# Third mixer of a transformer kernel: S5 inputs ahead of the key latents, tap blocks turned in one tile, recurrences begun in the projection, S5 outputs ahead of the attention

### Which function is being tuned?

```python
def odd_mixer(h, pos, w_in, ...):
    u, c_q, c_kv, k_rope = split_cols(h @ w_in, ODD_SIZES)
    y_c = s5_group(u, ...)
    y_d = mla_group(c_q, c_kv, k_rope, pos, ...)
    return jnp.concatenate([y_c, y_d], axis=-1) @ w_out

def s5_group(u, lam_re, lam_im, log_step, b_re, b_im, c_re, c_im, d_skip, w_glu, b_glu):
    ...
    bu = jnp.einsum('bsgh,gph->bsgp', ug.astype(jnp.complex64), b_bar)
    a_el = jnp.broadcast_to(a_bar, bu.shape)
    _, state = lax.associative_scan(s5_combine, (a_el, bu), axis=1)
    ...
    y = jnp.real(jnp.einsum('bsgp,ghp->bsgh', state, cm)) + d_skip.astype(F32).reshape(S5_GROUPS, S5_GROUP) * ug
    y = jax.nn.gelu(y.reshape(bsz, s, S5_WIDTH))
    y = y * jax.nn.sigmoid(y @ w_glu.astype(F32) + b_glu.astype(F32))
    return y.astype(u.dtype)

def mla_group(c_q, c_kv, k_rope, pos, q_norm, w_uq, kv_norm, w_ukv):
    q = (rms_norm_2(c_q, q_norm) @ w_uq).reshape(bsz, s, MLA_HEADS, MLA_NOPE + MLA_ROPE)
    q_nope, q_rot = q[..., :MLA_NOPE], rope(q[..., MLA_NOPE:], pos)
    kv = (rms_norm_2(c_kv, kv_norm) @ w_ukv).reshape(bsz, s, MLA_HEADS, MLA_NOPE + MLA_V)
    ...
```

### Which lines change?

The columns of `od_in` are put in another order (query latents, half of `u`, key latents, the other half, rotary key), so the S5 inputs of the first two groups come ahead of the key latents. The eight turns of tap blocks, two between each pair of tiles before, run within tile 4. The tables of groups 0 and 1 are made in the down projection ahead of the mixer (`first_tables`), the spread of the tap weights (`BW`) and the cast of the positions move from DVE to ACT. DVE begins groups 0 and 1 within the projection, between its tiles, in buffers of their own, and ends all four groups and three of four GELU splits ahead of the first attention maximum. On PE, S5 outputs 2 and 3, three regroupings, key tiles 1 to 3 and the second half of the values leave the attention loop and stand ahead of it; the fill of its steps is dealt anew. The arithmetic is the same.

```diff
-        od_slot = lambda t: t + 4 if t < 6 else t - 6
+        od_slot = (4, 5, 6, 0, 1, 7, 8, 2, 3, 9)
+        U_TILE = (3, 4, 7, 8)
+        U_BANK = (7, 6, 4, 5)
...
-        S5X = [h_tile(6), h_tile(7)]
-        S5G = [h_tile(8), h_tile(9)]
-        S5H = [[h_tile(10 + 2 * i), h_tile(11 + 2 * i)] for i in range(2)]
...
+        S5X = [SG, SG, [h_tile(6), h_tile(7)], [h_tile(6), h_tile(7)]]
+        S5G = [[area(24240, S), area(24752, S)]] * 2 + [[h_tile(8), h_tile(9)]] * 2
+        S5H = [[area(26288, S), area(26800, S)], [h_tile(12), h_tile(13)], [h_tile(10), h_tile(11)],
...
-        MLA_FILL = (3, 3, 2, 2, 5, 6, 5, 0, 4, 4, 4, 4, 4, 4, 4, 4)
-        DONE_MLA = steps_done([(("uk", 1), 2), (("uk", 2), 2), (("uk", 3), 2), (("uv", 1), 4)]
-                              + [(tile, 4) for tile in tiles_of("glu") + tiles_of("out3a")], MLA_FILL, 16)
+        MLA_FILL = (0, 2) + (3,) * 10 + (4,) * 4
+        DONE_MLA = steps_done([(tile, 4) for tile in tiles_of("glu") + tiles_of("out3a")], MLA_FILL, 16)
...
-                mm.then_inc(s_s5t, 1)
+            def turns_b():
+
+                for i, b in enumerate((0, 4, 1, 5, 2, 6, 3, 7)):
+                    if i >= 2:
+                        pe.wait_ge(s_s5w, i - 1)
+                    for q in range(4):
+                        n = 4 * b + q
+                        mm = nc.tensor.transpose(ps[:, 5 + i % 2, P * q:P * q + P], BW[:, n // 16, n % 16, :], con("ident"))
+                    mm.then_inc(s_s5t, 1)
+                    yield
             def regroup_in(m):
-                pe.wait_ge(s_od, 7 + m)
+                pe.wait_ge(s_od, U_TILE[m] + 1)
+                if m == 0:
+                    pe.wait_ge(s_rr, NORM["mix3"] + 1)
                 if m == 1:
-                    pe.wait_ge(s_rr, NORM["ckv"] + 1)
...
-            turn_b(1)
-            turn_b(2)
-            turn_b(5)
-            turn_b(6)
-            tile("od_in", 7, HX)
-            turn_b(7)
-            norm_cols("ckv")
-            tile("od_in", 8, HX)
-            norm_spread("ckv")
-            regroup_in(0)
-            regroup_in(1)
-
             def inputs_of(s):
-                if s >= 2:
-                    pe.wait_ge(s_buf, s - 1)
-                pe.wait_ge(s_gs, s + 1)
...
+            for _ in zip(units(("od_in", 4), HX), turns_b()):
+                pass
             pe.wait_ge(s_s5w, 8)
+            norm_cols("cq")
+            regroup_in(0)
+            tile("od_in", 5, HX)
+            regroup_in(1)
             inputs_of(0)
+            norm_spread("cq")
+            tile("od_in", 6, HX)
+            tile("od_in", 7, HX)
+            inputs_of(1)
+            tile("od_in", 8, HX)
+            regroup_in(2)
             tile("od_in", 9, HX)
-            regroup_in(2)
+            regroup_in(3)
+            pe.wait_ge(s_buf, 2)
+            norm_cols("ckv")
             pe.wait_ge(s_mq, 3)
             tile("uq", 0, QC)
-            regroup_in(3)
+            inputs_of(2)
+            norm_spread("ckv")
             rotate_mla(0)
             tile("uq", 1, QC)
-            pe.wait_ge(s_gs, 4)
-            inputs_of(1)
             tile("uq", 2, QC)
             rotate_mla(1)
+            inputs_of(3)
             tile("uq", 3, QC)
             rotate_mla(2)
+            pe.wait_ge(s_s5c, 2)
+            outputs_of(0)
             tile("uq", 4, QC)
             tile("uq", 5, QC)
-            pe.wait_ge(s_s5c, 2)
-            outputs_of(0)
-            inputs_of(2)
+            outputs_of(1)
             pe.wait_ge(s_mq, 5)
             tile("uk", 0, KC)
             for _ in token_units(("uv", 0), KC):
                 pass
-            outputs_of(1)
-            inputs_of(3)
             regroup(0)
+            outputs_of(2)
+            tile("uk", 1, KC)
+            regroup(1)
+            tile("uk", 2, KC)
+            outputs_of(3)
+            tile("uk", 3, KC)
+            regroup(2)
             pe.wait_ge(s_roped, 16 + 3)
             mla_scores(0)
-            outputs_of(2)
-            regroup(1)
+            for _ in token_units(("uv", 1), KC):
+                pass
+            regroup(3)
             def mla_values(pair):
                 pe.wait_ge(s_pt, 32 + 4 * pair + 4)
@@ -1227,9 +1237,6 @@
                 mm.then_inc(s_dv, 1)
             def fill_mla():
-                for t in (1, 2, 3):
-                    yield from units(("uk", t), KC)
-                yield from token_units(("uv", 1), KC)
                 pe.wait_ge(s_yg, 4)
                 for t in range(4):
                     yield from units(("glu", t), YG)
@@ -1243,10 +1250,6 @@
                 pair, i = divmod(s, 4)
                 n = MLA_FILL[s]
                 run(fill, n // 2)
-                if s == 1:
-                    outputs_of(3)
-                if s == 2:
-                    regroup(3)
                 pe.wait_ge(s_pn, 32 + s + 1)
                 if s:
...
                 mm.then_inc(s_tr, 1)
                 if s + 2 < 16:
                     mla_scores(s + 2)
-                if s == 0:
-                    regroup(2)
                 run(fill, n - n // 2)
...
+                if t == 1:
+                    act.wait_ge(s_s5p, 2)
+                    turns(0)
+                    turns(1)
+                if t == 3:
+                    sines(0)
+                    sines(1)
+
+            ffn(2, "mix3", s5_scales, first_tables)
+
...
+            for half in range(2):
+                rows = slice(64 * half, 64 * half + 64)
+                for c in range(2):
+                    spread = nc.scalar.copy(BW[rows, c].rearrange("p t (j h n) -> p t j h n", j=TAPS, h=2)[:, :, :, half, :],
+                                            BB[rows, c])
+            spread.then_inc(s_s5b, 1)
...
+            act.wait_ge(s_pos, 32)
+            nc.scalar.copy(ANGM2, POSM.bitcast(I32)).then_inc(s_posf, 1)
...
                 act.wait_ge(s_regrouped, m + 1)
-                nc.scalar.copy(UU[:, 4 * m:4 * m + 4, :], four(ps[:, 6 + m % 2, :])).then_inc(s_gs, 1)
+                nc.scalar.copy(UU[:, 4 * m:4 * m + 4, :], four(ps[:, U_BANK[m], :])).then_inc(s_gs, 1)
             def square_od(n, k, t):
                 act.wait_ge(s_od, t + 1)
-                square(n, k, OD[:, 4 + t, :])
-
-            turns(0)
-            turns(1)
+                square(n, k, OD[:, od_slot[t], :])
+
+            turns(2)
+            turns(3)
             hi_to(last_panel("od_in", 3) + 4)
             for k in range(3):
                 square_od("cq", k, k)
-            copy_b(0)
-            turns(2)
             hi_to(last_panel("od_in", 4) + 4)
-            copy_b(1)
...
+            copy_in(1)
             hi_to(last_panel("od_in", 6) + 4)
-            copy_b(5)
-            copy_b(6)
-            hi_to(last_panel("od_in", 7) + 4)
-            copy_b(7)
-            root("ckv")
+            square_od("ckv", 1, 6)
             act.wait_ge(s_ang, 2)
             link(A_(SINM, ANGM, ACT.Sin))
             A_(COSM, ANGM, ACT.Sin, scale=0.5).then_inc(s_sin, 1)
-            sines(0)
+            hi_to(last_panel("od_in", 7) + 4)
             hi_to(last_panel("od_in", 8) + 4)
-            copy_in(0)
-            copy_in(1)
-            sines(1)
-            hi_to(last_panel("od_in") + 5)
             copy_in(2)
+            hi_to(last_panel("od_in") + 4)
+            copy_in(3)
+            root("ckv")
...
             act.wait_ge(gemm_done, last_panel("od_in") + 1)
+            hi_to(last_panel("od_in") + 5)
             sines(2)
             latent("uq", 0)
-            copy_in(3)
             latent("uq", 1)
             sines(3)
-            for t in range(2, 6):
-                latent("uq", t)
+            act.wait_ge(s_h2, 2)
+            latent("uq", 2)
+            latent("uq", 3)
             gelu(0)
+            latent("uq", 4)
+            latent("uq", 5)
+            gelu(1)
             latent("uk", 0)
             values(0)
-            gelu(1)
+            hi_to(last_panel("uv", 0) + 5)
             halve(0)
             gelu(2)
+            latent("uk", 1)
             halve(1)
+            latent("uk", 2)
+            gelu(3)
+            latent("uk", 3)
+            halve(2)
             nc.scalar.preload_act_table_set("exp_and_others")
-            hi_to(last_panel("uv", 0) + 5)
             def mla_exponentials(s):
...
                         act.sem_inc(s_gsig, 1)
             mla_exponentials(0)
+            values(1)
+            hi_to(last_panel("uv", 1) + 5)
+            halve(3)
             for s in range(16):
                 pair, i = divmod(s, 4)
                 beside_mla(s - 1)
                 if s < 15:
                     mla_exponentials(s + 1)
-                if s == 1:
-                    halve(2)
-                    gelu(3)
-                    nc.scalar.preload_act_table_set("exp_and_others")
...
-
-            def od(t):
-                scaled_out("od_in", t, OD[:, od_slot(t), :])
-                dve.sem_inc(s_od, 1)
-
             def fractions(s):
```

(221 more changed lines are left out.)

41 lines of the change are left out of this document (10 added, 31 removed).

### What did one profiled run look like?

The page is one execution under the profiler, slowest core; times in us unless marked ns, Lnnn a source line. Parts: engine busy times, 40 slices in busy tenths (PEclk is TensorE's granted clock), DMA queues, the critical chain, the costliest instruction groups (busy, mean ns, idle before and its releaser), DMA issues.

```text
span 2564.1 us, 30219 instructions
## 1 busy us (share of the span) xinstructions
PE 2482.4 (97%) x11742; PEld 1982.0 (77%) x11742; DVE 1310.1 (51%) x1960; ACT 868.5 (34%) x1360; POOL 1059.6 (41%) x830
## 2 busy tenths in 40 slices
PE   7999999999999999999989999999999889999998
PEld 6887767888888888876667778888888656788886
DVE  6336687543533321584756655596127855533301
ACT  4453345322322222334444433222224443322221
POOL 4322244544544444453222235454454222544442
PEclk9999999999999999999999999999999989999999
DMA  4212122322322233221111123232231012222232
GB/s 147 66 58 72 56 72 89 99 96 93 103 99 95 94 99 98 92 74 58 58 42 50 50 72 106 99 99 94 93 105 54 28 34 63 98 94 95 96 98 78
DMA packets 62574, 209.45 MB, mean 82 GB/s; under 512 B 6880, under 2 KB 9184, under 8 KB 62304
## 3 DMA queue, kind: packets, MB, share of 16 engines
q1 hardware_dynamic: 61424, 204.11, 24.3%
q10 hardware_dynamic: 1008, 3.41, 0.4%
HBM read 205.39 MB, written 2.10 MB: 81 GB/s over the span
## 4 chain that ended last, share of the span: by engine, by line
PE 86%; DVE 10%; ACT 2%; issue 1%; DMA 0%; DVEq 0%; ACTq 0%; SPq 0%
PE ps L617 24%; PE ps L619 24%; PE ps L618 24%; DVE T L2157 1%; PE ps L638 1%; PE ps L639 1%; PE ps L640 1%; PE ps L956 1%; PE ps L733 1%; ACT A L1594 1%; PE ps L725 1%; PE ps L970 1%; PE ps L984 1%; PE ps L754 1%; PE ps L756 1%
## 5 line engine op out<-in xcount | busy, mean ns | idle before, releaser
L588 POOL TENSOR_TENSOR w_lo<-w_raw,w_hi 128x512 fp32r<-128x512 f32 (+4 forms) x822 | 1049.9, 1301 | 1465.8 <-ACT w_hi L1290 1465.8
L617 PE MATMUL ps<-H,w_hi 128*128 128x512 f32 x1880 | 750.6, 399 | 22.6 <-DVEq L1852 12.9
L619 PE MATMUL ps<-H,w_lo 128*128 128x512 f32 x1880 | 736.5, 392 | 0.0
L618 PE MATMUL ps<-H,w_hi 128*128 128x512 f32 x1880 | 736.0, 391 | 0.0
L1290 ACT CAST w_hi<-w_raw 128x1024 fp32r<-128x1024 f32 (+4 forms) x411 | 403.0, 984 | 526.1 <-DMA w_raw<-in_weights_dram 519.7
L617 PEld LDWEIGHTS ps<-H,w_hi 128*128 128x128 f32 x1880 | 355.7, 189 | 110.4 <-issue 21.3
L617 PE MATMUL ps<-split,w_hi 128*128 128x512 f32 x1034 | 410.4, 397 | 6.9 <-issue 3.7
L619 PEld LDWEIGHTS ps<-H,w_lo 128*128 128x128 f32 x1880 | 355.2, 189 | 75.3
L618 PEld LDWEIGHTS ps<-H,w_hi 128*128 128x128 f32 x1880 | 355.9, 189 | 71.2 <-issue 1.7
L619 PE MATMUL ps<-split,w_lo 128*128 128x512 f32 x1034 | 404.2, 391 | 0.0
L618 PE MATMUL ps<-split,w_hi 128*128 128x512 f32 x1034 | 403.7, 390 | 0.0
(11 more groups left out here) (408 smaller groups left out, 2423.2 us busy)
## 6 DMA issues: line engine op xcount, KB each, us to landing
w_raw<-in_weights_dram SPq DMA_DIRECT2D x323, 512.0 KB, 3.6
w_raw<-in_weights_dram SPq DMA_DIRECT2D x48, 448.0 KB, 3.2
w_raw<-in_weights_dram SPq DMA_DIRECT2D x22, 256.0 KB, 2.6
X<-in_xt_dram SPq DMA_DIRECT2D x4, 512.0 KB, 7.9
out_dram<-A SPq DMA_DIRECT2D x8, 256.0 KB, 2.1
w_raw<-in_weights_dram SPq DMA_DIRECT2D x12, 128.0 KB, 2.0
w_raw<-in_weights_dram SPq DMA_DIRECT2D x6, 192.0 KB, 2.3
A<-in_w_gates_dram ACTq DMA_DIRECT2D x1, 1024.0 KB, 4.8
```

The costliest lines, as they stand in the source:

```text
L588: sub = nc.gpsimd.tensor_tensor(w_lo[:, p % NS, c], w_raw[:, p % NS, c], w_hi[:, p % NS, c].bitcast(F32), ALU.subtract)
L617: mm_(ps[:, bank, :], r(wh), xh, start=(k == 0), stop=False)
L618: mm_(ps[:, bank, :], r(wh), xl, start=False, stop=False)
L619: mm = mm_(ps[:, bank, :], r(wl), xh, start=False, stop=(k == kt - 1))
```

### How fast was the old version?

| what | value |
|---|---|
| median of three runs | 2565.39 us (2563.27 to 2565.74) |
| span of the profiled execution | 2564.1 us |
| PE busy | 2482.4 us, 97% of the span |
| PE weight loads busy | 1982.0 us, 77% |
| DVE busy | 1310.1 us, 51% |
| POOL busy | 1059.6 us, 41% |
| ACT busy | 868.5 us, 34% |
| mean granted TensorE clock | 0.986 |
| chain that ended last, by engine | PE 86%, DVE 10%, ACT 2%, issue 1% |

### What was predicted before the run?

TensorE was taken to set the time nearly everywhere, but DVE from about 2010 to 2080 us. A start 7 us later and an attention 21 us shorter summed to -14 us: 2551 us, between 2542 and 2562.

### Did it help?

Run time stayed within half a per cent, up by 0.17%.

The changed kernel takes 2569.07 us against 2564.48 us for the kernel before (medians of 20 runs each), a ratio of 1.0017 with a 95% interval of 1.0011 to 1.0023: slower by 4.6 us, where 14 us faster was forecast. The profiled execution spans 2567.7 us, against 2564.1 before.

What follows compares the result with a forecast made beforehand.

Steps and rivals of the forecast that it cites:

- The bound: From about 2010 to 2080 us: DVE's chain of waits, not TensorE, sets the time, 38.2 us up to the first attention maximum.
- how late the attention starts: Ahead of the attention: DVE, begun near 1978, needs 78 us and reaches the first maximum near 2056, 7 us later.
- the attention would run 21 us shorter: A forecast term, not a numbered run: attention 113 - 14 - 7 = 92 us, for work moved out, fewer waits, steadier clock.
- Half of the 28 us: Four windows around 2010 to 2080 us: idle PE and low clock allow some 28 us; 14 us, half, comes back.
- The way to the other side that was named: Projection: saturated DVE makes PE wait in many places, the clock falls, 2572 us; slower by over 0.2% had chance 0.08.

### Why was the prediction wrong?

**Main cause.** The change is two halves that work against each other, and the second costs more than the first gains. The first half, the new order in the projection with recurrences begun early, alone made the kernel 5.5 us faster (2558.43 us against 2563.9, ratio 0.9978, 0.9969 to 0.9986). The second half puts outputs, key tiles and values (PE) and the last recurrence and splits (DVE) ahead of the attention instead of between its steps; alone, it made the kernel 6.8 us slower (2570.73 us, ratio 1.0022, 1.0013 to 1.0031). With both it is 4.6 us slower than before (1.0017, 1.0011 to 1.0023), so on top of the first half the second costs 10.6 us, nearly twice what the first had gained. The forecast of -14 us had counted the second half among the gains.

**The bound was named rightly.** The prediction said that DVE, not PE, sets the time around the last recurrences. With 6.8 us of DVE work left out of the last group, the changed kernel took 2559.19 us, 9.9 us less.

**The step that failed: how late the attention starts.** It was forecast that DVE, begun near 1978 us, would need 78 us of operations and reach the first attention maximum near 2056, 7 us later than before. DVE began at 1972.0 and reached that maximum only at 2062.3. The operations were summed rightly: in these 90.2 us DVE was busy 75.0 us. But the forecast took them as if they ran without a pause. In the trace three GELU splits stand between the last states (ended at 2051.3) and that maximum, and the third needs a halving on ACT, which waits its turn behind a key tile and the GELU of output 3 (the last group's, made on PE from the last states): DVE waited 6.5 us there, and 4.2 us for the fourth split, ahead of the second maximum:

```profile
2060.43 0.56 DVE L1864 TENSOR_SCALAR split<-A 128x512 fp32r<-128x512 f32 x1 [6.52 <-ACT A L1767]
2062.28 0.62 DVE L2593 TENSOR_REDUCE small<-ps 128x1 f32<-128x128 f32 x2
2067.34 0.55 DVE L1864 TENSOR_SCALAR split<-A 128x512 fp32r<-128x512 f32 x1 [4.24 <-ACT A L1767]
```

Two rows of the kernel before were also misread; the second does not enter the sum. The row taken for the first maximum (2048.99) is that of the second step. The row taken for the start of the first recurrence (2010.78) is a rotation of queries; group 0 had begun at 1992.80. DVE's part of the kernel before:

```profile
1992.80 0.69 DVE L2526 TENSOR_TENSOR A<-ps,T 128x512 f32<-128x512 f32 x1 [0.22 <-DVE split L2450]
...
2010.78 0.69 DVE L2509 TENSOR_TENSOR H<-ps,A 128x512 f32<-128x512 f32 x1 [1.73 <-PE ps L1147]
...
2045.17 0.62 DVE L2572 TENSOR_REDUCE small<-ps 128x1 f32<-128x128 f32 x2
...
2048.99 0.88 DVE L2572 TENSOR_REDUCE small<-ps 128x1 f32<-128x256 f32 x2
```

Like for like, the first maximum went from 2045.17 to 2062.28, and the second, the row of the forecast, from 2048.99 to 2069.16: 20 us later instead of 7.

The early start bought little, too. Group 0 began 21 us earlier, and the last states ended only 4.5 us earlier (2055.8 before). From 1940 us to that end DVE was busy 86.9 of 111.3 us after the change and 90.7 of 115.8 before: its idle time stayed (24.4 and 25.1 us) and only moved. After the change DVE waited 6.9 and 3.2 us for PE just before group 0; before, it waited 4.6 and 4.3 us for PE and 4.5 us for ACT within the projection.

**The attention's length was nearer, but it can't be counted by itself.** It was forecast that the attention would run 21 us shorter, 14 us for work moved out and 7 us for fewer waits. From the first turn of probabilities to the last values it went from 108.7 to 92.3 us, 16.5 us shorter (2050.82 to 2159.55 before, 2070.91 to 2163.19 after), so this term was 4.5 us too large. Sum: 20.1 - 16.5 = 3.6 us, and the spans differ by 3.6 us. But start and length did not move independently. With the last output, two regroupings and two splits put back behind the start, and no fill in the first four steps, the attention began 14 us earlier (2056.87), ran 14.4 us longer, and the kernel took 2568.86 us, as long as before that edit. The work that the forecast moved out as a gain was what PE did while a step's maximum, exponential and normalisation ran on DVE and ACT: with key tiles and values moved out alone, PE was idle 5.7 us from 2060 to 2080, and 2.8 us with them in place.

**What the second half costs, by its parts.** With the last recurrence and two splits put ahead of the first maximum, on top of the first half alone, PE waited 9.5 us for the first normalisation, and the kernel took 2561.77 us (0.9989). With keys 1 to 3 and half the values put ahead of the attention instead, it took 2562.05 us (0.9993), with a clock of 0.67 from 2060 to 2080 us, where it had been 0.80. With both, 2568.86 us (1.0020), against 2558.43 us (0.9978) with neither. So each is likely to cost 3 to 4 us, though the interval of either overlaps that of the first half alone, and the pair surely costs some 10.

That the pair costs more than the sum of its parts is what the medians say; the intervals don't prove it. The traces say where it would lie. With key tiles ahead the attention begins as late under DVE's old order (2056.46) as under the new one (2056.87), so it is not the start. From 2080 to 2140 us PE is idle 4.8 and 4.5 us, but the clock of the three windows is 0.86, 0.91 and 1.00 with the key tiles alone ahead, and 0.74, 0.86 and 0.88 with both. Over all executions the median clock of the whole kernel is 0.990 with neither part or DVE's order alone, 0.988 with the key tiles, and 0.985 with both. What pulled the clock down with both stays open.

The Trainium skill says in "Perfetto Trace Analysis", section Optimization Strategy, that where the most contended engine changes from stage to stage, interleaving the stages may help. The four kernels agree: the one that keeps the last recurrence and the key tiles between the attention's steps is the fastest of them (2558.43 us).

**Half of the 28 us.** The forecast counted 28 us of PE's idle time and low clock in four windows, and took that half of it would come back. From 1940 to 2180 us PE was idle 17.5 us before, 24.1 us after, and 18.1 us in the first half alone. What the twelve windows of 20 us fell short of full clock, (1 - clock) x 20 us each, went from 17.0 us to 11.8 and to 10.2 us. So by its profile the first half gained clock and no idle time (the profiled execution took 2563.01 us, 4.6 above the median of eleven; its span shows 2.9 of the 5.5 us): it cut one wait of 6.5 us into waits of 2.1, 3.3 and 3.0 us and others, and the clock stayed at 1.00 through the first two. The second half, on top, added 6 us of idle time. In the changed kernel the long wait is back, 6.3 us before output 3, and behind it the clock falls:

```profile
2044.83 0.39 PE L621 MATMUL ps<-split,w_lo 128*128 128x512 f32 x1
2051.51 0.77 PE L1125 MATMUL ps<-A 128*128 128x128 f32 x2 [6.29 <-DVEq L2551]
2052.07 0.63 PE L1126 MATMUL ps<-H,A 128*128 128x127 f32 x2
2052.49 0.64 PE L1127 MATMUL ps<-H,A 128*128 128x127 f32 x2
```

A pair of matmuls starts every 0.43 us there; an earlier S5 output, at full clock, had 0.22 us. That is the lower of the two levels, 1.2 GHz.

**The way to the other side that was named** was a loss in the projection, where DVE would make PE wait in many places. PE does wait there (2.1 and 3.3 us), but the kernel with the first half alone has those waits as well and is 5.5 us faster. The loss came from the attention side. That the time named for it, 2572 us, is near the measured 2569.07 is luck.

### What carries over to other kernels?

Take a change with two halves apart before adding up: an earlier start for the engine that bounds the stretch gained here only while what its result releases stood no further back in program order than before. Work that can run at any time (here key and value tiles) was worth more between steps that wait for other engines; moved ahead of them, it filled one wait and opened another. Sum an engine's work up to a point only after asking, for each operation on the way, which other engine has to answer first, and compare with the same operation in the kernel before.

### What did the runs show of the hardware?

In both kernels, an operation of DVE that stood beside a large memset on POOL ended only after the memset. The change took the spread (7.5 us) and the cast (4.4 us) off DVE at this place, and the next DVE operation was caught in the same way. DVE and POOL of the changed kernel:

```profile
1918.49 2.89 DVE L1864 TENSOR_SCALAR H<-X,V_ 128x512 fp32r<-128x512 f32 x1 [0.25 <-DVE X L1896]
...
1932.14 4.85 DVE L2231 TENSOR_SCALAR A<-A 128x512 f32<-128x512 f32 x1
1937.03 0.43 DVE L2232 TENSOR_SCALAR A<-A 128x512 f32<-128x512 f32 x1
```

```profile
1917.58 3.52 POOL L598 MEMSET A<- 128x4096 f32 x1 [7.04 <-PE ps L621]
...
1933.19 3.52 POOL L598 MEMSET A<- 128x4096 f32 x1
```

An operation whose like takes 0.43 us took 4.85 us (it had begun 1.05 us ahead of the memset), and one that mostly takes 0.49 us in this kernel took 2.89 us; each ended 0.28 us after its memset. In the kernel before, the cast took 4.42 us beside the second memset (3.51 us) and ended 0.28 us after it. So the 11.9 us taken off DVE bought little there: it came to the copy of the norm (L1868 before, L1882 after) at 1940.24 instead of 1941.94. That the one causes the other was not tried on the chip. The Trainium skill, "GPSIMD Engine Reference", section Key points, says that the two engines share their SBUF interfaces and get in each other's way when a DVE instruction runs in a two-port mode or has two SBUF inputs; the trace agrees with sharing, and no run here shows the mode.
